# Where the second scale unit's rows stand in the TensorE order of the key/value projection

**Profile.** The page is one execution under the profiler, slowest core; times in us unless marked ns, Lnnn a source line. Parts: engine busy times, 40 slices in busy tenths (PEclk is TensorE's granted clock), DMA queues, the critical chain, the costliest instruction groups (busy, mean ns, idle before and its releaser), DMA issues.

```text
span 539.9 us, 9104 instructions; the slowest of 8 cores (530.0 to 539.9 us)
## 1 busy us (share of the span) xinstructions
PE 501.4 (93%) x3634; PEld 424.8 (79%) x3634; DVE 333.1 (62%) x733; ACT 202.6 (38%) x411; POOL 26.6 (5%) x39
## 2 busy tenths in 40 slices
PE   6899986998888999999999999977998999999994
PEld 4557676876554565579999999977998999998993
DVE  3529448765864685824466665545257767888665
ACT  3323477554322343522421212111254653443443
POOL 0000203120100000000000000000003000001000
PEclk9999997999897999999999999999999999999998
DMA  8999974236899459865999999999996079999901
GB/s 230 315 338 315 334 258 147 97 133 238 257 336 341 158 181 327 310 230 210 316 323 345 337 348 342 337 347 341 327 338 269 1 227 320 339 339 343 395 27 39
DMA packets 18186, 145.15 MB, mean 269 GB/s; under 512 B 2016, under 2 KB 2144, under 8 KB 5344
## 3 DMA queue, kind: packets, MB, share of 16 engines
q1 hardware_dynamic: 18144, 144.56, 78.7%
HBM read 144.03 MB, written 0.52 MB: 268 GB/s over the span
## 4 chain that ended last, share of the span: by engine, by line
PE 68%; DMA 16%; DVE 8%; ACT 3%; issue 2%; SPq 1%; POOL 0%; DVEq 0%; ACTq 0%; POOLq 0%
PE ps L1659 24%; DMA adr<-adr_dram 10%; PE ps L1681 6%; PE ps L1668 4%; PE ps L1555 4%; DMA xn<-xn_dram 3%; PE ps L1615 3%; DMA ada<-ada_dram 3%; PE ps L1401 2%; PE ps L1564 2%; PE ps L1247 2%; DVE adr L1077 2%; PE ps L1543 2%; PE ps L1293 2%; PE ps L1288 2%
## 5 line engine op out<-in xcount | busy, mean ns | idle before, releaser
L1659 PE MATMUL ps<-h,slot 128*128 128x147 f32 (+1 forms) x1408 | 174.7, 281 | 0.0
L1659 PEld LDWEIGHTS ps<-h,slot 128*128 128x128 f32 x1408 | 172.3, 190 | 1.7
L1077 DVE SCALAR_TENSOR_TENSOR adr<-adr,crow 128x1024 f32<-128x1024 f32 x60 | 71.0, 1220 | 21.6 <-DMA adr<-adr_dram 21.5
L771 ACT ACTIVATE cu<-ps,cst 128x145 f32<-128x145 f32 (+1 forms) x88 | 40.4, 463 | 93.3 <-PE ps L1659 93.2
L1176 DVE SCALAR_TENSOR_TENSOR cv<-ps,cst,cu 128x145 f32<-128x145 f32 (+1 forms) x88 | 31.4, 356 | 42.0 <-ACT cu L771 41.8
L1668 PE MATMUL ps<-gt,slot 128*128 128x145 f32 x352 | 48.6, 293 | 5.8 <-DVE gt L1193 5.7
L1668 PEld LDWEIGHTS ps<-gt,slot 128*128 128x128 f32 x352 | 45.8, 193 | 6.9 <-DVE gt L1193 6.9
L745 ACT ACTIVATE pr<-ps 128x588 f32<-128x588 f32 x40 | 24.7, 659 | 45.7 <-PE ps L1544 45.7
L777 ACT ACTIVATE sg<-cv 128x145 f32<-128x145 f32 (+1 forms) x44 | 14.0, 317 | 71.3 <-DVE cv L1177 71.3
L1177 DVE SCALAR_TENSOR_TENSOR cv<-ps,cst,cv 128x145 f32<-128x145 f32 (+1 forms) x88 | 31.7, 361 | 3.1
L1169 DVE TENSOR_TENSOR w_lo<-slot,w_hi 128x1024 fp32r<-128x1024 f32 x22 | 26.9, 1222 | 6.6 <-ACT w_hi L766 5.4
(11 more groups left out here) (232 smaller groups left out, 707.5 us busy)
## 6 DMA issues: line engine op xcount, KB each, us to landing
slot<-ffn_dram SPq DMA_DIRECT2D x44, 1536.0 KB, 18.3
adr<-adr_dram SPq DMA_DIRECT2D x30, 1024.0 KB, 14.9
ada<-ada_dram SPq DMA_DIRECT2D x11, 1024.0 KB, 7.1
xn<-xn_dram SPq DMA_DIRECT2D x10, 512.0 KB, 9.3
xr<-xk_dram SPq DMA_DIRECT2D x4, 1024.0 KB, 13.2
wq<-wq_dram SPq DMA_DIRECT2D x1, 4096.0 KB, 20.8
wo<-wo_dram SPq DMA_DIRECT2D x2, 2048.0 KB, 15.8
adg<-adr_dram SPq DMA_DIRECT2D x4, 1024.0 KB, 16.1
```

Source lines behind the costliest of these rows:

```text
L771: act.activation(cu[g % 2][z][:, 0:w - 2], ps[:, 2 * (g % 2) + z, 1:w - 1], ACT.Identity, bias=cst[:, cw(l, 3, z) + i:cw(l, 3, z) + i + 1] ...
L1077: inst = dve.scalar_tensor_tensor(w[:, e, :], w[:, e, :], 1.0, crow[:, :], ALU.mult, ALU.mult, accum_out=mraw[:, 2 * u + e:2 * u + e + 1])
L1659: mm = pe.matmul(ps[:, 2 * (g % 2) + z, 0:w], slot[g % NS][:, c:c + P], h[:, k, a:b], start=k == 0, stop=k == FT - 1)
```

**Starting point.**

- median of 5 runs: 539.59 us (538.24 to 541.23)
- profiled execution: time, span of its slowest core (core 4): 541.96 us, 539.9 us
- spans of the 8 cores: 530.0 to 539.9 us
- TensorE matmul busy (core 4): 501.4 us, 93%
- ScalarE, VectorE busy: 202.6 us, 333.1 us
- 0 to 20 us: TensorE busy, granted clock, DMA share: 15.13 us, 1.00, 0.90
- 20 to 40 us: 18.35 us, 1.00, 0.99
- 40 to 60 us: 20.00 us, 1.00, 0.98
- 60 to 70 us: 8.78 us, 1.00, 1.01
- 70 to 80 us: 8.38 us, 1.00, 0.74
- 80 to 90 us: 5.77 us, 0.80, 0.63
- 90 to 100 us: 10.00 us, 0.85, 0.00

**Task.**

```python
def modulation(vec, w, b):
    mod = (jax.nn.silu(vec) @ w + b)[:, None, :]
    return jnp.split(mod, N_MOD, axis=-1)

def modulate(h, shift, scale):
    return h * (1 + scale) + shift
...
        sh1, sc1, g1, sh2, sc2, g2 = modulation(c, ada_w[i], ada_b[i])
        csh1, csc1, cg1, csh2, csc2, cg2 = modulation(c_vec, ada_w[i], ada_b[i])
        hx = modulate(rmsnorm(x, norm_w[i, 0]), sh1, sc1)
        hc = modulate(rmsnorm(xc, norm_w[i, 0]), csh1, csc1)
...
        qkv = h @ wqkv
```

**Patch.** The rows and columns of unit 1 move ahead in TensorE's order. `rows(1)` stood behind the first products of tiles 0 and 1, and `columns(1)` between the two first slices of tile 2. Now `rows(1)` stands ahead of tile 0, and `columns(1)` between the first products of tiles 0 and 1. Tile 2's two slices are one call. No instruction is added, taken away or altered, and no other engine's order changes.

```diff
@@ -1324,14 +1324,12 @@
             rows(0)
             keep_warm(4, 1)
             columns(0)
             keep_warm(4, 5)
             pe.wait_ge(crow_ready, 4)
+            rows(1)
             tile(0, 0, 2)
+            columns(1)
             tile(1, 0, 2)
-            rows(1)
-            tile(2, 0, 1)
-            columns(1)
-            tile(2, 1, 2)
+            tile(2, 0, 2)
             tile(3, 0, 2)
             tile(0, 2, 4)
             rows(2)
```

More of the change, by code:

```diff
@@ L1326, in _ @@
             columns(0)
-            keep_warm(4, 5)
             pe.wait_ge(crow_ready, 4)
+            rows(1)
             tile(0, 0, 2)
+            columns(1)
             tile(1, 0, 2)
-            rows(1)
-            tile(2, 0, 1)
-            columns(1)
-            tile(2, 1, 2)
+            tile(2, 0, 2)
             tile(3, 0, 2)
```

**Outcome.** Slower: a run takes 3.3% more time than it did.

The kernel with the change took 556.88 us (median of 6, 554.3 to 560.33) against 539.72 us (median of 10, 538.24 to 549.39) of the kernel before. The ratio is 1.0327 with a 95% interval of 1.0282 to 1.0373: 17.2 us slower, well outside the range that was forecast.

What follows compares the result with a forecast made beforehand. The prediction took TensorE to be bound, where the change acts, by the landing of the second unit of modulation weights. Left-over delay 1.0 us plus clock 1.4 us gave 2.4 us over 539.6: 542.0 us, range 539.0 to 545.5.

Steps and rivals of the forecast that it cites:

- The hole in TensorE's work: TensorE's wait before the rows of unit 1, at about 21.65 us: grows from 1.70 to about 5.4 us.
- All TensorE work behind: TensorE after the hole, up to the rows of unit 4: moves back by 3.7 us; the warm-up records absorb nothing.
- Slack takes up all but 1 us of it: DMA queues run dry perhaps 1 us, not 3.7; ScalarE's 3.5 us token-row wait absorbs nearly all its delay; about 1 us remains.
- The clock may fall in the hole: TensorE's granted clock at 21 us: a 5.4 us hole may lower it, estimated at 1.4 us, half of what might reach the end.
- A shorter wait of TensorE for ScalarE's tile ksq: Strongest no-slowdown way: clock holds, slack swallows the delay, the 4.2 us ksq wait shrinks, its dip goes; 538.5 us.
- The clock as a term of 1.4 us: Second term of the sum, for a clock dip at the hole near 21 us: 1.4 us of the 2.4 us slowdown.

Runs made afterwards that it cites:

- the move alone: Against the changed kernel, the 5 warm-up products behind the first columns are kept, so only rows and columns of unit 1 move; 558.33 us, ratio 1.0099 to the kernel before.

**Why the prediction was wrong: 2.4 us were forecast and 17.2 us came.**

**The main cause.** The measured 17.2 us (556.88 against 539.72 us) are mostly a long stretch at a granted TensorE clock of 0.81 on at least one pair of cores in each of the 14 recorded executions of the changed kernel. In the profiled one it held cores 4 to 7 from about 29 to 191 us. Cores with it took 553.5 us on the mean and cores of the same kernel without it 538.2 us: 15.3 us. Nine of the ten times of the kernel before on that chip were 538.2 to 542.4 us, which leaves no room for such a pair. That the stretch makes the difference is shown by the cores; that the change made the stretch is not.

**What the change costs by itself.** On a second chip, where both kernels ran almost free of the stretch, the changed kernel took 1.0057 times the time of the kernel before (1.0037 to 1.0077), 3.1 us. With TensorE's idle time filled with 24 warm-up products and the changed order kept, the ratio there was 1.0024 (1.0005 to 1.0043), 1.3 us. So the later work costs 1.3 us and the fall of the clock to 0.50 another 1.8 us. By the mean spans of cores without the stretch the later work costs 2.0 us on that chip and 2.6 us on another, and all of the change 4.0 us on that chip. On a chip where most cores had the stretch in both kernels, the change cost those cores 6.5 us (553.2 against 546.7 us), and the ratio of the times was 1.0153 (1.0100 to 1.0207).

**What stays open.** Whether the change brought the stretch on at the first chip is not settled. For it stands that there the changed kernel had it every time and the kernel before hardly ever. Against it stands that on two other chips the kernel before had it in 107 of 116 pairs of cores and the changed order, in its several forms and filled or not, in 83 of 120; that with the idle time alone (the first context products left out) one execution had the full dip and no stretch; that with only the 5 warm-up products left out it came at 22 us without a long idle time; and that in two traces with the hole, of the changed kernel on another chip and of the move alone, it began only at 78 and 88 us, when the clock had been back at 1.00 for some 50 and 60 us. In the profiled execution on the first chip it began at 29 us, 4 to 5 us after the dip on the slowest core, and no other trace with the hole has it so close. No run is known to have come to the first chip again.

Step by step:

- *The hole in TensorE's work grows from 1.70 to about 5.4 us.* Right in kind, short in size: it was 6.60 us on the slowest core and 4.6 to 6.6 us on all. The step overlooked that the change also takes out the 5 warm-up products, 1.36 us ahead of the hole. With them kept, the cores idled 3.7 to 6.3 us, the clock fell all the same on each of them and cores without the stretch stood at 537.3 us, against 538.2 us on the first chip, so this error did not decide the outcome.
- *All TensorE work behind moves back by 3.7 us.* Borne out, across two chips: with the hole filled the load of the query weights was issued 3.7 us later, 58.1 instead of 54.4 us (means of 8 cores).
- *Slack takes up all but 1 us of it, in the DMA queues and in ScalarE's wait of 3.5 us for the token rows.* Right in kind, somewhat short in size: with the hole filled the query weights landed 1.7 us later (75.0 against 73.2 us, means of 8 cores), ScalarE's longest wait for the token rows was at most 1.7 us on any core, where the kernel before had up to 3.5 us, and 1.3 us reached the time (0.3 to 2.3 us), or 2.0 to 2.6 us by the cores without the stretch.
- *The clock may fall in the hole; 1.4 us at the end.* For the fall itself the size was near: 1.8 us. The 1.4 us were a guess (half of what might reach the end), so that is partly luck. The clock fell on all 48 cores of the six traces with the hole, to 0.50, and the rows of unit 1 took 1.93 instead of 1.07 us. By the Trainium skill, page "TensorE: Matmul & The Clock Gate", Part 1, the array is at 1.2 GHz when idle and at 2.4 GHz when busy. The traces agree: 0.50 from 18 us, 1.00 by 25 us in the profiled execution.
- *A shorter wait of TensorE for ScalarE's tile ksq, and no clock dip behind it, as the way to no slowdown.* It was there, and too small: on the chip almost free of the stretch the slowest core waited 1.8 us instead of 4.2 us and kept 1.00 from 80 to 100 us instead of 0.80 and 0.85, and none of its 8 cores dipped there, where 4 of the kernel before did.
- *The clock as a term of 1.4 us, and the range of 539.0 to 545.5 us built on it.* This is the step that failed. The term priced only a dip in the hole. A stretch at 0.81 that lasts for 160 us was put at nothing: the undisturbed clock of the kernel before was taken as given for the kernel after. It cost 15.3 us on the cores that had it. On the chip almost free of the stretch the changed kernel took 544.4 us, inside the range; on the first chip, with the stretch, it took 556.9 us. The Trainium skill, page "TensorE: Matmul & The Clock Gate", Part 1, names a limiter that passes 13 of 16 pulses, which is 0.81, once three cores of a die do dense matmuls, for the whole die and as long as the load lasts. The level agrees with the traces. Its reach and its length do not: here it took single pairs of cores (in one execution 4 and 5 had a mean clock of 0.93, with 6 and 7 at 0.98), though all cores run the same program, and in the profiled execution it ended at 191 us with TensorE busy for the whole of the microseconds before and behind. Where they differ, the measurement decides.

**What to carry to other kernels.**

Look twice before work that fills a wait for a DMA is moved behind it. Here 3.67 us of products came to stand behind a landing that did not move. Of the 3.7 us lost at once slack gave back a third to two thirds on cores without the stretch, and the idle time of 4 to 8 us also halved TensorE's clock, which stayed at half for the first 3 to 6 us of the work behind it. Where the order is needed, fill the hole with products nobody reads; that gave back 1.8 of 3.1 us. And before a difference of a few per cent in a kernel on all cores is put down to an edit, read the granted clock of every core: compare cores without a long stretch at a reduced clock with such cores, and run both kernels again at another time and on another chip.

**What the runs showed of the hardware that was not expected.**

- The stretch at 0.81 has a nearly fixed length, whenever it starts: 29 to 191 us in the changed kernel, 22 to about 182 us with the 5 warm-up products left out, 75 to 235 us in the filled kernel. On all 32 cores of the seven traces that have it, it lasts about 160 to 162 us. In the changed kernel it ended while TensorE was busy for the whole of each microsecond from 190 to 193 us. Its start is not fixed: 20 to 29 us in two traces, 72 to 88 us on cores of six. It cost a core about 14 us in the kernel before (546.7 against 533.0 us).
- It depends strongly on the chip or on the hour: the kernel before had it in 73 of 80 and 34 of 36 pairs of cores on two chips. On a third none of 92 pairs had a mean clock of one stretch, and 4 had lower means still (0.81 to 0.91), of which no trace was taken.
- It strikes pairs of cores: in every recorded execution both cores of a pair (0 and 1, 2 and 3, and so on) had a low mean clock or neither had. It can take from one pair to all four in one execution.
